# One pass for the convolution sum, another order and precision of weight groups, and a token-major down projection, in an eight-core hybrid decoder block

## The chip, the cores and the metric

One Trainium2 chip, all eight cores. Each core computes 128 of the 1024 tokens and reads every weight itself; nothing is exchanged. The metric is device microseconds of the slowest core.

## The reference

```python
h = rmsnorm(x, norm_mix)                       # x: 1024 tokens x 1024
proj = h @ w_in + b_in                         # 1024 -> 5 x 1024
val, gate, pool_in, gate_a, gate_b = split(proj)
u = causal_dwconv(val * sigmoid(gate), conv_dw_w, conv_dw_b)   # 31 taps
ya = silu(layernorm(u)) @ conv_w_out
yb = grouped(trailing_means(2, 4, 8, 16) - token, pool_w) * pool_scale
x = x + (sigmoid(gate_a) * ya + sigmoid(gate_b) * yb) @ mix_w_out
u = causal_dwconv(rmsnorm(x, norm_ffn) @ ffn_w_up, ...)        # 1024 -> 5632, 3 taps
a, g = split(u)
x = x + (gelu(a) * g) @ ffn_w_down             # 2816 -> 1024
return rmsnorm(x, norm_final)
```

## The kernel before

Activations lie channel-major: 128 channels on the partitions, tokens along the free axis. A core holds its 128 tokens with 32 earlier ones (T = 160) for the convolutions, N = 130 from the gates on.

The weights come as one stream of 124 groups of 128 x 1024 float32 (512 KB); the list `GROUPS` sets their order, and every engine walks it. SyncE (SP) loads two groups (a chunk) at a time into a ring of `RAW` = 9 chunks and reuses a slot when both its groups are free. Groups are named by kind and number: g and v (gate and value of the convolution, 8 each, in turns), p (pool input), b and a (gates), w (pool maps, 2), o (conv output), x (mix), u (up, 44), d (down, 22). 

A native group is multiplied in float32, eight matmuls from its raw slot, and its slot is free when TensorE is done with it. A split group (list `SPLIT`) is first cut into two bfloat16 halves: ScalarE copies the high half (L292, `high_halves`, `HI_AHEAD` = 9 groups ahead), VectorE subtracts to get the low half (L427, `lows`, `LO_AHEAD` = 6 ahead), and TensorE does three bfloat16 matmuls for each tile (L637 to L639). Its raw slot is free after the low half. Each engine runs its instructions in the written order, so a waiting high half holds up the evictions behind it.

Convolution: for each tile of 128 channels, ScalarE makes `ACT_TAPS` = 9 products (L362) into rows of their own, GpSimd makes the other 22 in one instruction (L598), VectorE sums the nine rows (L462) and then everything (L466). Two buffers are used in turns. LayerNorm statistics are matmuls with a constant matrix (`mean`, L628), before p6 and before b0. The silu and its bfloat16 halves stand at b3 and a0.

Mix: group x_c is the c-th slice of input channels, and all eight output tiles are summed over all x groups in three PSUM banks; the o and x groups alternate with a lag of 3. x1, its norm (L506, L382, L511, L301, L421, L518) and its halves follow after the last x. Down: the same, channel-major, eight 128-column float32 matmuls a group into two banks, d_p standing after u_{2p+7}. Six PSUM banks rotate for the outputs up to w, four from o on; TensorE waits until the bank's last content is evicted.

Of the kernel before, what the change touches and what calls it, by code (L numbers as in the profile page):

```python
# [9 lines left out]
EPS = 1e-6  # L10
CORES = 8
# [22 lines left out]
_cols = {}  # L34
_n = 0
for _name, _w in (("norm_mix", KT), ("b_in", 5 * KT), ("conv_w", KT * TAPS), ("conv_b", KT), ("ln_g", KT),
                  ("ln_b", KT), ("scale", KT), ("norm_ffn", KT), ("norm_final", KT), ("ffn_w", 2 * FT * FTAPS),
                  ("ffn_b", 2 * FT), ("edge", NG * EDGE), ("has_past", 1)):
    _cols[_name] = _n
    _n += _w  # L40
# [6 lines left out]
MIX_LAG, DOWN_LAG = 3, 3  # L47
GROUPS = [(kind, c) for c in range(KT) for kind in "gv"]
GROUPS += [(kind, c) for kind in "pba" for c in range(KT)] + [("w", c) for c in range(NG // 2)]
for _m in range(KT + MIX_LAG):  # L50
    GROUPS += [("o", _m)] if _m < KT else []
    GROUPS += [("x", _m - MIX_LAG)] if _m >= MIX_LAG else []
# [10 lines left out]
NATIVE = (AT["b", 0], AT["b", 1])  # L63
SPLIT = [n for n, (kind, c) in enumerate(GROUPS) if kind in "baoxu" and n not in NATIVE]
# [5 lines left out]
RING = 12  # L70

HI_AHEAD, LO_AHEAD = 9, 6
FR = 4

WARM, WARM_MEAN, WARM_NORM = 8, 2, 9


ACT_TAPS = 9
POOL_TAPS = TAPS - ACT_TAPS
CONV_COLS = (TAPS + 1) * N  # L80
# [9 lines left out]
MEAN_BEFORE = AT["p", 6]  # L90
DIFF_AT = AT["p", 5]
SQUARE_AT = AT["p", 6]
VAR_BEFORE = AT["b", 0]
STD_AT = AT["b", 1]
INV_AT = AT["b", 2]
SWISH_AT = AT["b", 3]
Z_SPLIT_AT = AT["a", 0]


def hi_step(n):  # L100

    return n - HI_AHEAD


def lo_step(n):

    return n - LO_AHEAD
# [29 lines left out]
def build(nc, x, par_in, stream, out):  # L137
# [9 lines left out]
    with ctx:  # L147
# [9 lines left out]
        def tiles(t, w):  # L157
# [3 lines left out]
        eps, mean_w = sb("eps", 1), sb("mean_w", P)  # L161
        xs_t, xg_t = sb("xs", KT * T), sb("xg", KT * T)
# [10 lines left out]
        sga_t, sgb_t = sb("sga", KT * N), sb("sgb", KT * N)  # L173

        shared = sb("shared", max(CONV_BUFS * CONV_COLS, 3 * KT * N + 3 * FR * OWN, 4 * KT * N))
# [4 lines left out]
        mg_hi_t, mg_lo_t = sb("mg_hi", KT * N, bf16), sb("mg_lo", KT * N, bf16)  # L180
        z_hi_t, z_lo_t = xg_t[:, 0:KT * N // 2].bitcast(bf16), xg_t[:, KT * N // 2:KT * N].bitcast(bf16)
        h2_hi_t, h2_lo_t = h_hi_t[:, 0:KT * N], h_lo_t[:, 0:KT * N]
        ps = ctx.enter_context(nc.psum_tensor("ps", [P, 8 * BANK], f32))

        xs, sq, xg, h_hi, h_lo, sig, glu = (tiles(t, T) for t in (xs_t, sq_t, xg_t, h_hi_t, h_lo_t, sig_t, glu_t))
        acc, sga, sgb, z, z_hi, z_lo, mg, mg_hi, mg_lo, x1, h2_hi, h2_lo = (
            tiles(t, N) for t in (acc_t, sga_t, sgb_t, z_t, z_hi_t, z_lo_t, mg_t, mg_hi_t, mg_lo_t, x1_t, h2_hi_t, h2_lo_t))
        conv = [tiles(shared[:, i * CONV_COLS:i * CONV_COLS + (POOL_TAPS + 1) * N], POOL_TAPS + 1) for i in range(CONV_BUFS)]
        conv_rows = [tiles(shared[:, i * CONV_COLS + (POOL_TAPS + 1) * N:(i + 1) * CONV_COLS], N) for i in range(CONV_BUFS)]
        pool_in, sums, pooled = tiles(pool_t, PT), tiles(sum_t, PT), tiles(mean_t, N)  # L190
        up_conv, prod = tiles(up_t, OWN), tiles(prod_t, OWN)

        x1_sq, hg, ln_sq = mg, z, tiles(shared[:, 3 * KT * N:4 * KT * N], N)
        x2, x2_sq, res = acc[:, :, 0:OWN], mg[:, :, 0:OWN], sga[:, :, 0:OWN]
# [7 lines left out]
        def mix_acc(m):  # L202
            return bank(MIX_BANK + m // MIX_PER_BANK, m % MIX_PER_BANK * N, N)

        def down_acc(m):
            return bank(DOWN_BANK + m // DOWN_PER_BANK, m % DOWN_PER_BANK * OWN, OWN)

        def par1(name, i=0):
            return par[:, _cols[name] + i:_cols[name] + i + 1]
# [9 lines left out]
        def windows(t, k):  # L219

            return bass.AP(tensor=t.tensor, offset=t.offset, ap=[t.ap[0], [1, t.shape[-1]], [1, k]])

        def over_tiles(t, k):
            return t.unsqueeze(1).broadcast_to([P, k, t.shape[-1]])

        par_loaded, first_loaded, out_stored, root_ready = sems("par_loaded", "first_loaded", "out_stored", "root_ready")
# [5 lines left out]
        sig_table, sig_made, sig_done, glu_done, conv_a, conv_p, added_part, added = sems(  # L232
            "sig_table", "sig_made", "sig_done", "glu_done", "conv_a", "conv_p", "added_part", "added")
# [4 lines left out]
        mix_bank_done, down_bank_done = sems("mix_bank_done", "down_bank_done")  # L238
        ya_done, mg_done, mg_hi_done, mg_lo_done = sems("ya_done", "mg_done", "mg_hi_done", "mg_lo_done")
        x1_done, x1_sqd, n2_mean, n2_std, n2_inv, x1_gained, h2_done, h2_hi_done, h2_lo_done = sems(  # L240
            "x1_done", "x1_sqd", "n2_mean", "n2_std", "n2_inv", "x1_gained", "h2_done", "h2_hi_done", "h2_lo_done")
        tap2_done, tap1_done, tap0_done, gelu_done, prod_done = sems(
# [22 lines left out]
        def _(sp):  # L265
            for i, (k0, k1) in enumerate(HALVES):
                sp.dma_start(xs_t[:, k0 * T:k1 * T], x[:, k0 * T:k1 * T]).then_inc(x_loaded[i], 16)
# [18 lines left out]
        def _(act):  # L286
# [7 lines left out]
            def high_halves(n):  # L294
                for m in SPLIT:
                    if hi_step(m) == n:
                        high_half(m)
# [490 lines left out]
```

## Time and profile before

| what | value |
|---|---|
| median of 3 runs (lowest to highest) | 255.03 us (253.93 to 255.13) |
| profiled execution | 254.21 us, of which the span of the slowest core is 252.4 us |
| spans of the eight cores | 249.8 to 252.4 us |
| TensorE, VectorE, ScalarE, GpSimd busy | 90%, 77%, 62%, 37% of the span |
| DMA | 66.90 MB read and written, mean 265 GB/s |

The span is counted from the first to the last instruction of the core. In a row of instructions, `xN` is their number (a float32 matmul is recorded as two), and the part in brackets is idle time before the group with what ended it. The share of busy time is a mean over stages with different limits.

### The profile page before, as it was taken

The numbers are of one execution on the slowest core, as the hardware profiler recorded it, in microseconds if no ns is written. First come the engines' busy times: TensorE is split into PE (matmuls) and PEld (weight loads), VectorE is DVE, ScalarE is ACT, GpSimd is POOL, SyncE is SP. The second block draws the span as 40 slices with busy tenths as digits, with TensorE's granted clock in tenths as the row PEclk, the third lists the DMA queues.
The fourth block names the chain that finished last, engine by engine and source line by source line (L and its number), as shares of the span: only waits on it lengthen the run. The fifth ranks groups of instructions, "written<-read, shape, count | busy, mean of one in ns | idle before, by whom it ended". The sixth has DMA issues, their size and how long they took to land.

```text
span 252.4 us, 6516 instructions; the slowest of 8 cores (249.8 to 252.4 us)
## 1 busy us (share of the span) xinstructions
PE 226.1 (90%) x2694; PEld 223.1 (88%) x2694; DVE 195.0 (77%) x277; ACT 157.4 (62%) x307; POOL 92.6 (37%) x62
## 2 busy tenths in 40 slices
PE   7699999999089958999986799999999999999990
PEld 7599999998089958999975699999999999999980
DVE  0643999999999927989998779987886877865243
ACT  3058656656826999968775489765756757632420
POOL 0009999999966200006330002413232242230100
PEclk9979999999859997999997999999999999999997
DMA  6999999999924599979999995599999999950002
GB/s 147 270 334 317 347 323 334 322 326 341 323 103 145 188 247 334 328 295 300 286 336 325 351 330 219 182 286 326 328 331 339 331 338 338 336 213 0 3 0 83
DMA packets 10589, 66.90 MB, mean 265 GB/s; under 512 B 1088, under 2 KB 2112, under 8 KB 2752
## 3 DMA queue, kind: packets, MB, share of 16 engines
q1 hardware_dynamic: 10560, 66.50, 80.9%
q8 instruction: 21, 0.34, 0.6%
q14 instruction: 8, 0.07, 0.1%
HBM read 65.97 MB, written 0.52 MB: 263 GB/s over the span
## 4 chain that ended last, share of the span: by engine, by line
PE 57%; DVE 24%; issue 8%; ACT 7%; DMA 2%; DVEq 0%; ACTq 0%
PE ps L634 24%; PE ps L637 9%; PE ps L639 9%; PE ps L638 9%; DVE w_lo L427 8%; DVE shared L462 7%; PE ps L628 5%; DVE acc L466 3%; DMA xs<-in_x 2%; ACT shared L335 1%; DVE rstd L421 1%; ACT w_hi L292 1%; DVE glu L451 1%; ACT L353 1%; DVE shared L499 1%
## 5 line engine op out<-in xcount | busy, mean ns | idle before, releaser
L427 DVE TENSOR_TENSOR w_lo<-raw,w_hi 128x1024 bf16<-128x1024 f32 x74 | 91.1, 1251 | 6.3 <-ACT w_hi L292 6.3
L637 PE MATMUL ps<-h_lo,w_hi 128*128 128x130 bf16 x464 | 81.5, 222 | 4.8 <-ACT sgb L353 3.5
L638 PE MATMUL ps<-h_hi,w_hi 128*128 128x130 bf16 x464 | 81.4, 221 | 0.0
L639 PE MATMUL ps<-h_hi,w_lo 128*128 128x130 bf16 x464 | 81.4, 221 | 0.0
L292 ACT ACTIVATE w_hi<-raw 128x1024 bf16<-128x1024 f32 x74 | 77.2, 1054 | 1.3 <-DMA raw<-in_stream 1.2
L634 PE MATMUL ps<-xg,raw 128*128 128x160 f32 (+2 forms) x416 | 58.4, 305 | 2.5 <-DVE xg L441 2.4
L634 PEld LDWEIGHTS ps<-xg,raw 128*128 128x128 f32 x416 | 57.9, 200 | 3.1 <-issue 3.1
L619 POOL TENSOR_TENSOR shared<-shared 128x128 f32<-128x128 f32 x22 | 24.4, 1110 | 82.5 <-DVE shared L534 54.5
L598 POOL TENSOR_TENSOR shared<-glu,par 128x2860 f32<-128x2860 f32 x8 | 47.3, 6003 | 18.2 <-DVE glu L451 18.2
L637 PEld LDWEIGHTS ps<-h_lo,w_hi 128*128 128x128 bf16 x464 | 45.7, 98 | 5.6 <-issue 4.8
L534 DVE SCALAR_TENSOR_TENSOR shared<-ps,par,shared 128x128 f32<-128x128 f32 x88 | 30.6, 349 | 21.5 <-ACT shared L400 20.0
L638 PEld LDWEIGHTS ps<-h_hi,w_hi 128*128 128x128 bf16 x464 | 45.8, 99 | 0.2
L639 PEld LDWEIGHTS ps<-h_hi,w_lo 128*128 128x128 bf16 x464 | 45.5, 98 | 0.0
L634 PE MATMUL ps<-shared,raw 128*128 128x128 f32 x352 | 43.4, 278 | 0.0
L634 PEld LDWEIGHTS ps<-shared,raw 128*128 128x128 f32 x352 | 40.8, 192 | 0.0
L400 ACT ACTIVATE shared<-ps,par 128x128 f32<-128x128 f32 x44 | 20.1, 457 | 32.1 <-PE ps L639 32.0
L362 ACT ACTIVATE shared<-glu,par 128x130 f32<-128x130 f32 x72 | 23.5, 401 | 17.4 <-DVE glu L451 17.4
L466 DVE TENSOR_REDUCE acc<-shared 128x130 f32<-128x2990 f32 x8 | 26.1, 3268 | 1.2 <-DVE shared L462 0.5
L607 POOL TENSOR_TENSOR mg_lo<-shared,mg_hi 128x130 bf16<-128x130 f32 x8 | 8.0, 1005 | 40.0 <-ACT mg_hi L375 40.0
L462 DVE TENSOR_REDUCE shared<-shared 128x130 f32<-128x1170 f32 x8 | 18.8, 2345 | 0.0
L628 PE MATMUL ps<-shared,mean_w 128*128 128x130 f32 (+2 forms) x64 | 12.3, 364 | 3.4 <-ACT shared L382 2.3
L628 PEld LDWEIGHTS ps<-shared,mean_w 128*128 128x128 f32 x64 | 11.4, 260 | 4.1 <-ACT shared L382 2.5
(79 smaller groups left out, 230.4 us busy)
## 6 DMA issues: line engine op xcount, KB each, us to landing
raw<-in_stream SPq DMA_DIRECT2D x61, 1024.0 KB, 13.6
raw<-in_stream SPq DMA_DIRECT2D x2, 512.0 KB, 9.5
xs<-in_x SPq DMA_DIRECT2D x2, 320.0 KB, 4.2
out<-sga SPq DMA_DIRECT2D x2, 256.0 KB, 2.6
par<-in_par SPq DMA_DIRECT2D x1, 292.5 KB, 6.3
```

The costliest lines, as they stand in the source:

```text
L292: act.activation(half_of(w_hi, n), raw_of(n), ACT.Copy).then_inc(hi_done, 1)
L427: vec.tensor_tensor(half_of(w_lo, m), raw_of(m), half_of(w_hi, m), ALU.subtract).then_inc(lo_done, 1)
L462: vec.tensor_reduce(conv[m % CONV_BUFS][:, :, POOL_TAPS], conv_rows[m % CONV_BUFS].rearrange("p k n -> p n k"), mybir.AxisListType.X, ALU. ...
L466: vec.tensor_reduce(acc[:, m, :], conv[m % CONV_BUFS], mybir.AxisListType.X, ALU.add).then_inc(added, 1)
L534: vec.scalar_tensor_tensor(up_conv[:, c % (2 * FR), :], place((kind, c), OWN, k), par1("ffn_w", f * FTAPS + k), up_conv[:, c % (2 * FR), : ...
L598: pool.tensor_tensor(conv[c % CONV_BUFS][:, :, 0:POOL_TAPS], windows(glu[:, c, ACT_TAPS:ACT_TAPS + N], POOL_TAPS), over_tiles(w, N), ALU.m ...
L619: pool.tensor_tensor(prod[:, p % FR, :], up_conv[:, (c - 1) % (2 * FR), :], up_conv[:, c % (2 * FR), :], ALU.mult).then_inc(prod_done, 1)
L628: mm = nc.tensor.matmul(dst, mean_w[:, :], src[:, k, :], start=i == 0, stop=i == KT - 1)
L634: return nc.tensor.matmul(dst, raw_of(n)[:, j * P:(j + 1) * P], x[0], start=start, stop=stop, skip_group_check=shared)
L637: nc.tensor.matmul(dst, hi, x_lo, start=start, stop=False, skip_group_check=shared)
L638: nc.tensor.matmul(dst, hi, x_hi, start=False, stop=False, skip_group_check=shared)
L639: return nc.tensor.matmul(dst, lo, x_hi, start=False, stop=stop, skip_group_check=shared)
```

## The change

- Convolution: `ACT_TAPS` 9 -> 12. ScalarE and GpSimd write their products into one buffer, laid out token by token with the 31 taps side by side (each write is 31 floats, 124 bytes, from the one before), and VectorE sums once over 31. GpSimd's inner loop goes over tokens, not taps.
- Order and precision: the b gates come ahead of p and are all native; p3 to p7 are split; a6 and a7 come after the pool maps; all o come ahead of all x; x is native, by output tile; every second d (even numbers) is native, the odd ones split. 76 groups are split instead of 74.
- Mix by output tile: x1, its square, its share of the mean and its un-normed bfloat16 halves are made tile by tile. u0 to u2 are multiplied with un-normed input and scaled afterwards (`UNNORMED` = 3).
- Down: the product tile is the stationary operand and the weights move, 512 columns a matmul; the result is token-major. x1 is added to it by eight matmuls with the identity. The final norm is then a sum along the free axis with one factor for each token, and the output is stored token-major.
- Start: g0 is multiplied with un-normed input and scaled; parameters are loaded after the first weights.
- Looking ahead: `RING` 12 -> 13 split slots; for the first u and d groups the high halves stand up to 17 and the low halves up to 15 groups ahead. A 512 KB load of the final gain stands ahead of the chunk of u0.

```diff
+GROUPS += [(kind, c) for kind in "bp" for c in range(KT)] + [("a", c) for c in range(KT - 2)]
+GROUPS += [("w", c) for c in range(NG // 2)] + [("a", c) for c in range(KT - 2, KT)]
+GROUPS += [(kind, c) for kind in "ox" for c in range(KT)]
...
-NATIVE = (AT["b", 0], AT["b", 1])
-SPLIT = [n for n, (kind, c) in enumerate(GROUPS) if kind in "baoxu" and n not in NATIVE]
+NATIVE = [AT["b", c] for c in range(KT)] + [AT["p", c] for c in range(3)] + [AT["x", c] for c in range(KT)] + [AT["d", c] for c in range(0, FT, 2)]
+SPLIT = [n for n, (kind, c) in enumerate(GROUPS) if kind in "bpaoxud" and n not in NATIVE]
...
-RING = 12
+RING = 13
+MOST_AHEAD = 17
-ACT_TAPS = 9
+ACT_TAPS = 12
...
+def lead(n, usual, most):
+
+    if n < FFN_FROM:
+        return usual
+    return max(usual, most - (n - FFN_FROM) * 2 // 3)
...
+for _i, _g in enumerate(SPLIT):
+    _hi = max(_hi, _g - lead(_g, HI_AHEAD, MOST_AHEAD), SPLIT[_i - RING] + 1 if _i >= RING else _hi)
+    _lo = max(_lo, _g - lead(_g, LO_AHEAD, MOST_AHEAD - 2), _hi)
+    HI_STEP[_g], LO_STEP[_g] = _hi, _lo
...
-                    pool.tensor_tensor(conv[c % CONV_BUFS][:, :, 0:POOL_TAPS], windows(glu[:, c, ACT_TAPS:ACT_TAPS + N], POOL_TAPS),
-                                       over_tiles(w, N), ALU.mult).then_inc(conv_p, 1)
+                    pool.tensor_tensor(conv[c % CONV_BUFS][:, :, ACT_TAPS:TAPS].rearrange("p n k -> p k n"),
+                                       windows(glu[:, c, ACT_TAPS:ACT_TAPS + N], POOL_TAPS),
+                                       w.unsqueeze(2).broadcast_to([P, POOL_TAPS, N]), ALU.mult).then_inc(conv_p, 1)
...
+            def down(n, c, x):
+
+                for h in range(DOWN_BANKS):
+                    if n in NTH_SPLIT:
...
+                        nc.tensor.matmul(down_acc(h), x_lo, hi, start=False, stop=False, skip_group_check=True)
+                        nc.tensor.matmul(down_acc(h), x_hi, hi, start=False, stop=False, skip_group_check=True)
+                        mm = nc.tensor.matmul(down_acc(h), x_hi, lo, start=False, stop=c == FT - 1, skip_group_check=True)
+                    else:
+                        mm = nc.tensor.matmul(down_acc(h), x[0], half(raw_of(n), h), start=False, stop=c == FT - 1,
+                                              skip_group_check=True)
```

ScalarE around the last a gate, before (L355 evicts a gate, L292 makes a high half, `raw_loaded8` is the chunk slot it waits for; the last L355 here is a7, and the L292 around it belong to the o and x groups):

```order
L292 ACTIVATE w_hi<-raw 128x1024 [waits group_done,raw_loaded6]
L355 ACTIVATE sga<-ps,par 128x130 [waits group_done]
L292 ACTIVATE w_hi<-raw 128x1024 [waits group_done,raw_loaded6]
L292 ACTIVATE w_hi<-raw 128x1024 [waits group_done,raw_loaded7] x2
L375 ACTIVATE mg_hi<-shared 128x130 [waits mg_done]
L292 ACTIVATE w_hi<-raw 128x1024 [waits group_done,raw_loaded8]
```

The same place after (L320 makes a high half, L385 evicts a gate; the two rows L385 are a6 and a7):

```order
L320 ACTIVATE w_hi<-raw 128x1024 [waits group_done,raw_loaded5]
L320 ACTIVATE w_hi<-raw 128x1024 [waits group_done,raw_loaded6] x2
L385 ACTIVATE sg<-ps,head 128x130 [waits group_done]
L320 ACTIVATE w_hi<-raw 128x1024 [waits group_done,raw_loaded2]
L385 ACTIVATE sg<-ps,head 128x130 [waits group_done]
L320 ACTIVATE w_hi<-raw 128x1024 [waits group_done,raw_loaded2]
L320 ACTIVATE w_hi<-raw 128x1024 [waits group_done,raw_loaded3] x2
```

The eviction of a7 now stands behind the high half of u0, whose chunk (number 29, slot 2) is the thirtieth of the stream.

VectorE in the stretch of the o groups, after (L474 makes a low half, L553 clears the halo, L566 and L568 make the merged tile of one o group; before, from two o groups on, there were two low halves between neighbouring pairs):

```order
L532 SCALAR_TENSOR_TENSOR sg<-ps,par,sg 128x130 x4
L474 TENSOR_TENSOR w_lo<-raw,w_hi 128x1024 x2
L553 TENSOR_SCALAR sg<-sg,head 128x16x2
L566 TENSOR_TENSOR shared<-ps,sg 128x130
L568 TENSOR_TENSOR shared<-shared,sg 128x130
L474 TENSOR_TENSOR w_lo<-raw,w_hi 128x1024 x2
L566 TENSOR_TENSOR shared<-ps,sg 128x130
L568 TENSOR_TENSOR shared<-shared,sg 128x130
L474 TENSOR_TENSOR w_lo<-raw,w_hi 128x1024
```

The first merged tile waits for the last a gate (by L553), and the low halves of o7, u0 and u1 are queued between the first three.

VectorE in the convolution stage, before and then after (glu is the gated value of one tile, acc its sum):

```order
L451 SCALAR_TENSOR_TENSOR glu<-ps,par,sig 128x160
L462 TENSOR_REDUCE shared<-shared 128x130
L466 TENSOR_REDUCE acc<-shared 128x130
L451 SCALAR_TENSOR_TENSOR glu<-ps,par,sig 128x160
L462 TENSOR_REDUCE shared<-shared 128x130
```

```order
L494 TENSOR_TENSOR h_lo<-xg,h_hi 128x640 x2
L508 SCALAR_TENSOR_TENSOR glu<-ps,head,sig 128x160 x2
L514 TENSOR_REDUCE acc<-shared 128x130
L508 SCALAR_TENSOR_TENSOR glu<-ps,head,sig 128x160
L514 TENSOR_REDUCE acc<-shared 128x130
```

One sum stands where two stood.

## Rows read from the trace of the kernel before

**Rows 1.** The page: span, TensorE's busy time, and GB/s in 40 slices.
```profile
span 252.4 us, 6516 instructions; the slowest of 8 cores (249.8 to 252.4 us)
PE 226.1 (90%) x2694; PEld 223.1 (88%) x2694; DVE 195.0 (77%) x277; ACT 157.4 (62%) x307; POOL 92.6 (37%) x62
GB/s 147 270 334 317 347 323 334 322 326 341 323 103 145 188 247 334 328 295 300 286 336 325 351 330 219 182 286 326 328 331 339 331 338 338 336 213 0 3 0 83
```

**Rows 2.** Stretches: busy us (and instructions) of each engine, PEclk, DMA share, GB/s.
```profile
0.00:12.30 12.30, 8.39 (x32) 7.74 (x33) 4.40 (x12) 2.62 (x4) 0.44 (x6) 1.00 0.79 203
23.00:59.00 36.00, 35.92 (x272) 35.70 (x270) 35.36 (x20) 20.83 (x67) 36.00 (x7) 1.00 1.00 331
```

**Rows 3.** Who waited for whom, TensorE: us in total, times, longest.
```profile
PE ps L628 <- DVE acc L466: 7.5, 2, 5.5
PE ps L637 <- ACT sgb L353: 3.5, 1, 3.5
```

**Rows 4.** Groups by line, convolution stage: busy us, mean ns of one, idle before.
```profile
L598 POOL TENSOR_TENSOR shared<-glu,par 128x2860 f32<-128x2860 f32 x8 | 47.3, 6003 | 18.2 <-DVE glu L451 18.2
L466 DVE TENSOR_REDUCE acc<-shared 128x130 f32<-128x2990 f32 x8 | 26.1, 3268 | 1.2 <-DVE shared L462 0.5
L362 ACT ACTIVATE shared<-glu,par 128x130 f32<-128x130 f32 x72 | 23.5, 401 | 17.4 <-DVE glu L451 17.4
L462 DVE TENSOR_REDUCE shared<-shared 128x130 f32<-128x1170 f32 x8 | 18.8, 2345 | 0.0
```

**Rows 5.** Instructions in order of time, the first tiles: start us, us.
```profile
18.67 0.38 DVE L451 SCALAR_TENSOR_TENSOR glu<-ps,par,sig 128x160 f32<-128x160 f32 x1 [3.68 <-PE ps L634]
19.09 1.67 ACT L362 ACTIVATE shared<-glu,par 128x130 f32<-128x130 f32 x5 [2.17 <-DVE glu L451]
...
23.02 0.38 DVE L451 SCALAR_TENSOR_TENSOR glu<-ps,par,sig 128x160 f32<-128x160 f32 x1 [3.96 <-PE ps L634]
```

**Rows 6.** Instructions of ScalarE in order of time, b stage.
```profile
95.21 1.05 ACT L292 ACTIVATE w_hi<-raw 128x1024 bf16<-128x1024 f32 x1
96.16 0.36 ACT L353 ACTIVATE sgb<-ps,par 128x130 f32<-128x130 f32 x1
96.41 1.05 ACT L292 ACTIVATE w_hi<-raw 128x1024 bf16<-128x1024 f32 x1
```

**Rows 7.** The chain that ended last: start us, us, what.
```profile
113.06 1.13 DVE w_lo L427
...
139.91 0.38 ACT std L301
...
144.65 0.23 PE ps L637
154.68 1.84 PE ps L634 x16
159.24 1.84 PE ps L634 x16
```

**Rows 8.** Groups by line, o stage and FFN.
```profile
L427 DVE TENSOR_TENSOR w_lo<-raw,w_hi 128x1024 bf16<-128x1024 f32 x74 | 91.1, 1251 | 6.3 <-ACT w_hi L292 6.3
...
L534 DVE SCALAR_TENSOR_TENSOR shared<-ps,par,shared 128x128 f32<-128x128 f32 x88 | 30.6, 349 | 21.5 <-ACT shared L400 20.0
...
L499 DVE TENSOR_TENSOR shared<-shared,sgb 128x130 f32<-128x130 f32 x8 | 2.4, 295 | 0.3
...
L497 DVE TENSOR_TENSOR shared<-ps,sga 128x130 f32<-128x130 f32 x8 | 2.3, 282 | 0.0
```

**Rows 9.** The tail in order of time: start us, us.
```profile
243.10 0.69 DVE L543 TENSOR_TENSOR acc<-ps,shared 128x512 f32<-128x512 f32 x1 [5.08 <-PE ps L634]
243.83 0.63 ACT L413 ACTIVATE shared<-acc 128x512 f32<-128x512 f32 x1 [4.86 <-DVE acc L543]
...
248.05 1.29 DVE L551 TENSOR_TENSOR sga<-sga,rstd 128x512 f32<-128x512 f32 x2
```

**Rows 10.** The output's issue row: KB each, us to landing.
```profile
out<-sga SPq DMA_DIRECT2D x2, 256.0 KB, 2.6
```

More of the change, by code:

```diff
@@ L200, in place, with down_acc, half @@
             return bank(BANK_OF[o], a, w)
[L202 to L206, printed above, removed]
+        def down_acc(h):
+            return bank(DOWN_BANK + h, 0, BANK)
+        def half(t, h):
+            return t[:, h * BANK:(h + 1) * BANK]
+        ident = par[:, _cols["ident"]:_cols["ident"] + P]
         def par1(name, i=0):
-            return par[:, _cols[name] + i:_cols[name] + i + 1]
+            t = head_t if name in ("norm_mix", "b_in", "has_past") else par
+            return t[:, _cols[name] + i:_cols[name] + i + 1]
         def raw_of(n):
@@ L278, in _ @@
                              stream[c * P:(c + 1) * P, a:]).then_inc(raw_loaded[c % RAW], 16)
-            for i, (k0, k1) in enumerate(HALVES):
-                sp.wait_ge(res_done, i + 1)
-                sp.dma_start(out.rearrange("p (k n) -> p k n", k=KT)[:, k0:k1, :], res[:, k0:k1, :]).then_inc(out_stored, 16)
-            sp.wait_ge(out_stored, 16 * len(HALVES))
+                if c == 0:
+                    sp.dma_start(par[:, :], par_in).then_inc(par_loaded, 16)
+            for h, done in enumerate((res_v, res_a)):
+                sp.wait_ge(done, 1)
+                sp.dma_start(out[:, h * BANK:(h + 1) * BANK], half(res, h)).then_inc(out_stored, 16)
+            sp.wait_ge(out_stored, 16 * DOWN_BANKS)
         @block.scalar
@@ L309, in _ @@
             act.activation(sq[:, k0:k1, :], xs[:, k0:k1, :], ACT.Square).then_inc(sq_a, 1)
+            for k in range(k0, k1):
+                act.activation(xu[:, k, :], xs[:, k, :], ACT.Copy, scale=par1("norm_mix", k)).then_inc(x_gained_a, 1)
             act.wait_ge(root_ready, 1)
@@ L494, in _ @@
                 lows(n)
+                if n == MIX_FROM:
+                    vec.wait_ge(sga_done, KT)
+                    vec.wait_ge(yb_done, KT)
+                    vec.tensor_scalar(halo, halo, par1("has_past"), None, ALU.mult).then_inc(halo_done, 1)
+                    vec.wait_ge(halo_done, 1)
+                if kind == "x":
+                    vec.wait_ge(group_done, n + 1)
+                    vec.tensor_tensor(x1[:, c, :], place((kind, c), N), xs[:, c, T - N:T], ALU.add).then_inc(x1_done, 1)
+                    vec.wait_ge(x1_done, c + 1)
+                    vec.tensor_scalar(hg[:, c, :], x1[:, c, :], par1("norm_ffn", c), None, ALU.mult).then_inc(x1_gained, 1)
+                    for k in range(max(0, c - 1), c + (c == KT - 1)):
+                        vec.wait_ge(hu_hi_done, k + 1)
+                        vec.tensor_tensor(hu_lo[:, k, :], hg[:, k, :], hu_hi[:, k, :], ALU.subtract).then_inc(hu_lo_done, 1)
                 if kind == "o":
@@ L544, in _ @@
-            vec.wait_ge(x2_done, len(HALVES))
-            for k in range(KT):
-                vec.tensor_scalar(res[:, k, :], x2[:, k, :], par1("norm_final", k), None, ALU.mult).then_inc(x2_gained, 1)
-            invert(OWN, nf_std, nf_inv)
+            vec.wait_ge(gain_loaded, 16)
+            vec.wait_ge(x2_sqd, 1)
+            vec.tensor_scalar(sq_sum[:, 2:3], sq_sum[:, 0:1], 1.0 / DM, EPS, ALU.mult, ALU.add).then_inc(nf_part, 1)
+            vec.tensor_tensor(half(res, 0), down_acc(0), half(gain, 0), ALU.mult).then_inc(x2_gained, 1)
@@ L556, in _ @@
             pool.memset(mean_w[:, :], 1.0 / DM).then_inc(consts, 1)
+            pool.wait_ge(x_loaded[0], 16)
             pool.wait_ge(par_loaded, 16)
@@ L688, in _, with x1_tile @@
                 mm.then_inc(group_done, 1)
+            def x1_tile(k):
+                pe.wait_ge(x1_sqd, k + 1)
+                mm = nc.tensor.matmul(bank(STAT_BANK, 0, N), mean_w[:, :], x1_sq[:, k, :], start=k == 0, stop=k == KT - 1)
+                if k == KT - 1:
+                    mm.then_inc(n2_mean, 1)
+                nc.tensor.matmul(bank(DOWN_BANK + k // DOWN_PER_BANK, k % DOWN_PER_BANK * P, P), x1[:, k, TAIL:N], ident,
+                                 start=k % DOWN_PER_BANK == 0, stop=False, skip_group_check=True)
             for n in range(MIX_FROM, FFN_FROM):
```

339 lines of the change are left out of this document (185 added, 154 removed).

## The prediction, made before the changed kernel ran

> **What bounds the kernel now.** I first read the page: TensorE is busy 90% of 252.4 us, and the DMA slices stand near 330 GB/s wherever they are not cut off [rows 1]. So I looked for the stretches in which TensorE stands, and for what the weights allow. The reader should see three things.
>
> First, the waits of TensorE are few and long: 7.5 us for the last sums of the convolution and 3.5 us for a gate's eviction behind the silu [rows 3]. The sums are late because GpSimd needs 6.0 us for a tile and VectorE 2.35 + 3.27 + 0.38 = 6.0 us [rows 4, 5], while TensorE finishes a pair g, v in 23.02 - 18.67 = 4.35 us, 2.18 us a group [rows 5].
>
> Second, from one norm's square root to the first normed matmul of the FFN pass 144.65 - 139.91 = 4.74 us; after that TensorE never waits: a native d takes 1.84 us, three groups take 159.24 - 154.68 = 4.56 us, so a split u takes (4.56 - 1.84) / 2 = 1.36 us [rows 7].
>
> Third, DMA: in the first 12.3 us it moves 203 GB/s, so 2.5 MB, and then 331 GB/s at a busy share of 1.00 [rows 2]; that is 1.58 us for a group of 0.524 MB. It is below TensorE's 1.84 us for a native group and above its 1.36 us for a split one. TensorE bounds this kernel, with DMA close behind.
>
> **The change, part by part.** I walk to three milestones.
>
> *Start.* g0 no longer waits for the norm. Nothing else moves ahead of the first glu but that g0's 2.4 us, and ScalarE's sigmoid still stands behind the same table load, so I take glu0 at 18.67 - 2.2 = 16.5 us.
>
> *Convolution.* GpSimd: 19 x 130 = 2470 products instead of 2860, at its own rate 6.003 x 2470 / 2860 = 5.18 us. VectorE: 4030 values at 3.268 / 2990 us each (the contiguous sum) = 4.40 us, + 0.38. ScalarE: five taps take 1.67 us [rows 5], twelve 4.0, and under 0.7 us for the two sigmoid steps. GpSimd is last: 16.5 + 8 x 5.18 = 58 us, + 4.4 = 62.9 us for the last sum. By then TensorE has done the conv groups (35 us) and, with b now next, the eight native b (1.84 x 130 / 128 = 1.87 us each, 15 us): 12 + 50 = 62 us. The 7.5 us wait is gone; b in front hides it.
>
> The unknown price is that of the writes, 124 bytes apart. The nearest row is VectorE's strided read: L462 takes 2345 / 1170 = 2.00 ns an element, L466 1.09 [rows 4], a ratio of 1.83. Applied to GpSimd it is 9.5 us a tile; the lower bound is 5.18. I take 5.18, because GpSimd already needs 2.10 ns an element, twice VectorE, which leaves room to hide a write in; both ends go into the range. The Trainium skill, page "SBUF — State Buffer", section "Door 1: The DMA port swizzle (why `[64,N]` ≈ `[32,N]`)", speaks against this edit: accesses run at full speed only within one 16-byte line, and each step to another line pays. By that rule L462's ratio would hold for the new writes also, and the sum would be that of the strided rival below instead of mine; the trace agrees with the rule for VectorE's read (2.00 against 1.09 ns) and shows no strided write.
>
> *To w1.* From 63 us: three native p of 146 columns 3 x 2.10, five split ones 5 x 1.53, the variance 1.9, six a 8.2, two w 3.7, a6 and a7 2.7, o0 1.4: 63 + 31.9 = 95 us. ScalarE paces it (a high half and an eviction take 0.95 + 0.25 us [rows 6], plus silu and tables), so 96 to 97.
>
> *The wait that comes in its place.* ScalarE evicts a7 only after the high half of u0, whose chunk is the thirtieth. Its bytes: x 0.69 + parameters 0.34 + gain 0.52 + 60 x 0.524 = 33.0 MB. With 2.5 MB in 12.3 us and 331 GB/s afterwards it lands at 12.3 + 30.5 / 0.331 = 104.4 us; + 0.95 + 0.25 us, a7 is evicted at 105.7 us. DMA is bandwidth-bound here, so no earlier finish elsewhere helps. o1 needs a7's bank: TensorE stands for some 9 us, where before it had no stop at all. Behind that high half are queued the eviction, VectorE's halo step and all merged tiles. The reverse holds too: whatever the first half loses up to 9 us costs nothing.
>
> *o and x.* After a7 VectorE runs the halo step, eight merged pairs of under 0.58 us [rows 8] (0.55 net) and six low halves at 1.13 us [rows 7]: 0.3 + 4.4 + 6.8 = 11.5 us, to 117.2. TensorE's seven o take 9.5, so VectorE is last, and x0 ends at 117.4. Seven native x 13.1, six x1 tiles at two float32 matmuls of 0.23 us each 2.8: 133.3. The last tile's add, gain, high and low half are four instructions near 0.29 us and their signals, 1.7 us: u0 at **135.0 us**, where before it was at 144.65. Before, the o and x stretch had two low halves for each merged pair; x is native now and spares eight.
>
> *FFN.* 44 u x 1.36 = 59.8; 11 native d x 1.84 = 20.2 (the same 1024 columns); 11 split d of 6 x 512 = 3072 columns against the u's 24 x 130 = 3120, 1.34 each, 14.7. Sum 94.7 us, where before it was 66 / 3 x 4.56 = 100.3. To it comes a hold: the square root, inverse and four normed quarters keep their 4.74 us, and u0 to u2 cover only 4.1 of that and what precedes it; VectorE, free some 7 us after x7, then has two low halves, three scalings and eight taps (0.35 us each [rows 8]) before u7 may reuse the bank of u3. By that count u7 ends at x7 + 17.4 us and not 12.6: 4.5 us. FFN ends at 135.0 + 94.7 + 4.5 = **234.2**.
>
> DMA covers it: at 135 us it has filled the ring (18 groups ahead); the other 48 take 76 us. VectorE has, for six groups, five low halves and eight taps, 5 x 1.13 + 8 x 0.35 = 8.5 us against TensorE's 4 x 1.36 + 1.84 + 1.34 = 8.6: even, and the row of all low halves has 1.25 us [rows 8], which makes 9.1.
>
> *Tail.* Before, from 243.10 us to the end 9.3 us. Gone are the add 0.69, the mean by matmuls and the inverse of 128 columns. Left: square 0.63, root and inverse of one column (0.2 each, the least any instruction takes here), scale 0.65, store 2.6 and its issue, together 5.2 us [rows 9, 10].
>
> **Sum.** 234.2 + 5.2 = 239.4 us of span. The profiled execution had 254.21 around 252.4, so + 1.8 = 241.2; the median 255.03 lies 0.8 above that execution. I predict **242 us**.
>
> **The rivals.**
>
> *The a7 wait is small* (0.13). If DMA delivers sooner or banks give more room, VectorE's queue alone paces the o groups. Of the 9 us some 7 come back: 235 us. For it: slices up to 351 GB/s [rows 1]. Against: the stretch mean of 331 over 36 us.
>
> *The FFN is DMA-bound or VectorE-bound* (0.17). 66 groups at 1.58 us are 104.3, not 99.2: 247 us. For it: 8.6 us for six groups asks 366 GB/s, above what the slices hold; and the low halves at 1.25. Against: the full ring at its start, 18 groups, of which only 9 are needed.
>
> *Strided writes are dear* (0.07), the case on the other side. At 9.5 us a tile the convolution is 34.5 us longer; 9 us vanish in the a7 wait, 25 remain: 267 us. It turns slower than before at (255 - 242 + 9) / 8 = 2.75 us over 5.18, so from 7.9 us a tile. For it: L462. Against: the room above.
>
> *The change does not do what it says* (0.05): float32 rounds of 512 columns or the token-major sum take longer than counted, and the new order only moves waits; 255 us.
>
> My forecast has 0.58.
>
> **How the numbers follow.** A measurement tells this kernel from no change at about 0.5%, 1.3 us. The likeliest is 242; its own range is 238 to 246. To leave out no more than 0.2, the range takes in the two near rivals, with their own spread: 233 to 251. The first three cases, 0.88, are faster; of the last two 0.03 is no change and 0.09 slower.
>
> **What would show it.** GpSimd's product near 5.2 us and one sum near 4.4 us. No wait of TensorE for the last sum over 2 us. A high half on ScalarE waiting for DMA at 95 to 104 us, and TensorE waiting for a7's eviction for 6 to 10 us, probably with a lower granted clock after it. u0 near 135 us. TensorE waiting in u4 to u7 for VectorE for 3 to 6 us, then 8.6 us for six groups. A tail of 5 us. It goes wrong if the product takes over 7 us, if the split d is far from 1.34 us, or if ScalarE's high halves wait for DMA in the FFN.

## The result, and the profile after

The changed kernel takes 261.96 us (median of 5 runs, 261.23 to 273.27) beside 253.97 us of the kernel before (5 runs, 253.79 to 255.13): ratio 1.031, 95% interval [1.026, 1.037]. It is slower by 3%; 242 us were forecast, and a range of 233 to 251. Ratios leave out executions that a lower clock on one die made longer than the others of the same kernel, while medians take all: here the ratio rests on two of the five, and all five lie at 261.23 us or more.

The profiled execution spans 259.9 us. Before any wait is read, its cores have to be looked at one by one. The view gives for each core span and mean granted TensorE clock:

```profile
core 0: 245.5 us, clock 0.955
...
core 2: 255.7 us, clock 0.874
core 3: 259.9 us, clock 0.862
core 4: 259.2 us, clock 0.867
...
core 7: 244.5 us, clock 0.961
```

Eight cores run the same program, four of them 11 to 15 us longer than the others. They come as pairs 2/3 and 4/5, one of either die. Stretches of core 3 (columns: busy us and matmul records of TensorE, its granted clock, DMA share, GB/s):

```profile
13.00:14.00 1.00, 1.00 (x9) 1.00 0.98 311
14.00:15.00 1.00, 0.13 (x1) 0.83 1.02 328
...
20.00:30.00 10.00, 10.00 (x63) 0.81 0.99 321
...
160.00:170.00 10.00, 6.48 (x86) 0.75 0.98 341
170.00:180.00 10.00, 10.00 (x114) 0.87 0.43 156
180.00:190.00 10.00, 10.00 (x118) 1.00 1.00 332
```

and of core 0, where the start of the kernel is the same:

```profile
13.00:14.00 1.00, 1.00 (x10) 1.00 1.03 360
14.00:15.00 1.00, 0.56 (x5) 1.00 1.03 320
...
20.00:30.00 10.00, 10.00 (x76) 1.00 0.99 331
...
100.00:110.00 10.00, 1.30 (x13) 0.50 1.00 340
110.00:120.00 10.00, 10.00 (x143) 0.79 0.64 226
```

On core 3 the clock falls to 0.81 at 14 us, is still there at 160 us, and back at 1.00 by 180. At 0.81 a 10 us stretch holds 63 matmul records where core 0 has 76, so 0.83 of them. The busy column does not tell the reader this: both show 10.00 of 10.00.

The rest of the difference to the forecast is read on core 0, which never has that clock. GpSimd's product and VectorE's sum on the page, for [rows 4]:

```profile
L658 POOL TENSOR_TENSOR shared<-glu,par 128x2470 f32<-128x2470 f32 x8 | 37.9, 4731 | 19.0 <-DVE glu L508 19.0
L514 DVE TENSOR_REDUCE acc<-shared 128x130 f32<-128x4030 f32 x8 | 34.7, 4342 | 0.7 <-POOL shared L658 0.7
```

Its waits (us in total, times, longest), for [rows 3]:

```profile
ACT w_hi L320 <- DMA raw<-in_stream: 24.7, 14, 13.8
...
PE ps L698 <- ACT sg L385: 13.6, 1, 13.6
```

and its chain from w1 to the first norm of the FFN (start us, us, what), for [rows 7]:

```profile
91.37 0.38 SPq L301
91.80 15.41 DMA raw<-in_stream
...
108.20 0.36 ACT sg L385
...
121.03 5.42 PE ps L695 x48
...
139.49 0.36 ACT std L329
```

The 7.5 us wait for the last sums is gone. TensorE finishes o0 at 95.1 us and stands 13.6 us for a7's eviction (13.6 to 14.8 us on the four cores at full clock), which stands behind the high half of a chunk that lands at 107.2 us. The same two places of the chain on core 3, where the clock is 0.81:

```profile
99.69 4.35 PE ps L695 x32
...
104.53 0.37 SPq L301
104.94 12.65 DMA raw<-in_stream
...
118.59 0.36 ACT sg L385
...
153.80 0.36 ACT std L329
```

w1 ends at 99.69 + 4.35 = 104.0 us, where core 0 had 90.9 (89.73 + 1.15); TensorE then waits 10.3 us for a7; a7's eviction is 118.59 - 108.20 = 10.4 us later than on core 0, the norm 153.80 - 139.49 = 14.3 us, the end 259.9 - 245.5 = 14.4 us. All of the loss against core 0 is made ahead of the FFN. After it nothing more is added, although the clock is low for another 20 us (to about 174 us): there VectorE's first low halves and scalings pace TensorE, not its own clock.

### The profile page after: what moved, and what is told of

Read it like the earlier page. It is cut to its first block, busy times and chain, and to the rows that moved or that the text cites. A ratio compares the mean times of both kernels' runs of the same rounds, so it can differ in the third digit from the quotient of the medians.

```text
span 259.9 us, 5930 instructions; the slowest of 8 cores (243.9 to 259.9 us)
## 1 busy us (share of the span) xinstructions
PE 236.2 (91%) x2358; PEld 214.7 (83%) x2358; DVE 190.3 (73%) x276; ACT 171.7 (66%) x347; POOL 87.6 (34%) x65
## 4 chain that ended last, share of the span: by engine, by line
PE 80%; DMA 10%; DVE 4%; ACT 3%; issue 1%; SPq 1%; ACTq 0%; DVEq 0%
PE ps L695 32%; PE ps L698 11%; PE ps L699 11%; PE ps L700 11%; DMA raw<-in_stream 10%; PE ps L712 8%; PE ps L710 2%; PE ps L709 2%; PE ps L708 2%; PE ps L689 2%; DVE w_lo L474 1%; ACT w_hi L320 1%; DVE shared L596 1%; PE ps L773 1%; PE ps L776 1%
## 5 line engine op out<-in xcount | busy, mean ns | idle before, releaser
L474 DVE TENSOR_TENSOR w_lo<-raw,w_hi 128x1024 bf16<-128x1024 f32 x76 | 93.5, 1252 | 1.2 <-ACT w_hi L320 1.2
L320 ACT ACTIVATE w_hi<-raw 128x1024 bf16<-128x1024 f32 x76 | 79.1, 1046 | 15.1 <-DMA raw<-in_stream 14.9
L698 PE MATMUL ps<-h_lo,w_hi 128*128 128x130 bf16 (+1 forms) x432 | 80.9, 229 | 3.5 <-DVE shared L596 2.5
L699 PE MATMUL ps<-h_hi,w_hi 128*128 128x130 bf16 (+1 forms) x432 | 81.0, 228 | 0.0
L700 PE MATMUL ps<-h_hi,w_lo 128*128 128x130 bf16 (+1 forms) x432 | 81.0, 229 | 0.0
L658 POOL TENSOR_TENSOR shared<-glu,par 128x2470 f32<-128x2470 f32 x8 | 37.9, 4731 | 19.0 <-DVE glu L508 19.0
L514 DVE TENSOR_REDUCE acc<-shared 128x130 f32<-128x4030 f32 x8 | 34.7, 4342 | 0.7 <-POOL shared L658 0.7
L698 PE MATMUL ps<-xg,w_hi 128*128 128x130 bf16 x88 | 19.3, 251 | 10.3 <-ACT sg L385 10.3
L712 PE MATMUL ps<-raw,shared 128*128 128x512 f32 x44 | 21.7, 616 | 0.0
L699 PE MATMUL ps<-xg,w_hi 128*128 128x130 bf16 x88 | 19.3, 252 | 0.0
L700 PE MATMUL ps<-xg,w_lo 128*128 128x130 bf16 x88 | 19.2, 251 | 0.0
L698 PEld LDWEIGHTS ps<-xg,w_hi 128*128 128x128 bf16 x88 | 10.1, 115 | 10.4 <-issue 10.4
L695 PE MATMUL ps<-shared,raw 128*128 128x130 f32 x128 | 18.2, 308 | 0.0
```

The lines of the kernel that those rows point to most:

```text
L320: act.activation(half_of(w_hi, n), raw_of(n), ACT.Copy).then_inc(hi_done, 1)
L474: vec.tensor_tensor(half_of(w_lo, m), raw_of(m), half_of(w_hi, m), ALU.subtract).then_inc(lo_done, 1)
L514: vec.tensor_reduce(acc[:, m, :], conv[m % CONV_BUFS], mybir.AxisListType.X, ALU.add).then_inc(added, 1)
L658: pool.tensor_tensor(conv[c % CONV_BUFS][:, :, ACT_TAPS:TAPS].rearrange("p n k -> p k n"), windows(glu[:, c, ACT_TAPS:ACT_TAPS + N], POOL_ ...
L695: return nc.tensor.matmul(dst, raw_of(n)[:, j * P:(j + 1) * P], x[0], start=start, stop=stop, skip_group_check=shared)
L698: nc.tensor.matmul(dst, hi, x_lo, start=start, stop=False, skip_group_check=shared)
```

## The experiments

In this section "a pair at 0.81" is a pair of neighbouring cores (0/1, 2/3, 4/5, 6/7) whose mean granted clock over an execution is below 0.93; such a pair has "fallen". "Free" cores are the others, and a free execution has no fallen pair. The changed kernel has no free execution. The runs are from three chips: the repeat of the pause from one, the pause after the first group, the turned product and the native d from another (the second chip below), all others from a third (the first chip below); for the first five executions of the changed kernel the chip is not known.

### The pause at the start

The first question was what brings the clock down. In before TensorE stood 2.35 to 4.00 us between the mean and g0, which needs the normed x; now g0 waits only for its weights. That wait is not gone everywhere: in the profiled execution it was 0 to 2.06 us, the longest on core 2, which fell.

```profile
10.11 0.40 PE L695 MATMUL ps<-sg,raw 128*128 128x160 f32 x1 [2.06 <-DMA raw<-in_stream]
```

The edit makes it a pause of 2.3 us on every core:

```diff
+                        pe.wait_ge(normed, 1)    # ahead of g0's output tile
```

> One wait is added to the changed kernel: TensorE starts g0 only when the first quarter is normed, so that it stands for about 2 us after the mean, as in the kernel before; nothing else moves. Theory S (the start): the granted clock of some cores fell to 0.81 at 14 us because TensorE now goes into the projections at full clock with no gap; then no core shows 0.81, and the median is 246 to 248 us. Theory L (the load of the changed kernel as a whole trips it, wherever it starts): some cores still show a mean clock of 0.86 to 0.87 and the median stays at 260 to 263 us. Theory A (the 10 us wait for a7 and the rest are the loss, the clock only follows): 260 to 263 us too.

247.46 us median (6 runs), ratio 0.970 [0.966, 0.974] to before: an edit that only makes TensorE wait 2.3 us makes the kernel 14 us faster. One pair of 24 is at 0.81, where theory S had none. The free cores' median is 244.2 us with the wait and without, so the wait itself costs nothing.

The other thing that precedes g0 is the row of warming matmuls.

```diff
-WARM = 8
+WARM = 0
```

> The changed kernel without the eight warming matmuls at its start (WARM = 0), so that TensorE is at the lower of its two clock levels when the mean and g0 begin. Theory S: the projections start at a granted clock of 0.50, no core shows 0.81, 246 to 249 us. Theory L: 0.81 on some cores all the same, 260 to 264 us.

260.42 us median, but from 247.6 to 262.25 over 7 runs, 5 of 28 pairs at 0.81: less often than the changed kernel, still in 5 executions of 7, and one pair is enough since the slowest core counts. The run did not do what it was made for: g0 did not start at half speed on all cores. Its sixteen records took 2.44 us on four cores of the profile, as with warming, and 2.80 to 4.37 us on the other four.

The kernel before with nothing but the early g0:

> The kernel before with the start of the changed one alone: g0 is multiplied with un-normed input right after the mean and scaled afterwards. Theory S: some cores at 0.81, slower than before, 258 to 268 us. Theory L and theory A: no 0.81, the same as before or up to 2 us faster, 251 to 254 us.

255.95 us (14 runs), ratio 0.997 [0.992, 1.001]. No theory had both more fallen pairs and the same time: 15 of 56 pairs fall, against 7 of 68 in the executions of before beside it, but it costs little. The fallen cores have 254.3 us, the free ones 249.6; only one execution, with two pairs low to the end (mean clock 0.81 and 0.83), took 271.7. GpSimd and VectorE set the pace of that kernel's first half, so TensorE's clock is mostly hidden behind them. The edit is also a weak test of the pause, because g0 still waited 1.40 to 3.98 us for its weights.

Was the first batch of the changed kernel a chance? The same kernel once more:

> The changed kernel itself, unedited, on this chip beside the others. Theory S: most executions with one or two pairs of cores at 0.81 for a part of the span, 260 to 263 us; if the lower clock belongs to the chip on which it was first measured, 247 us.

262.14 us (8 runs), 14 of 32 pairs. With the first five runs, 24 of 52 pairs and 13 of 13 executions. One pair of its profile, 2/3, fell only after 20 us, at work that is full on both sides of the step (core 2):

```profile
19.00:20.00 1.00, 1.00 (x9) 1.00 1.05 352
20.00:21.00 1.00, 1.00 (x9) 0.85 0.99 344
21.00:22.00 1.00, 1.00 (x8) 0.81 1.02 336
```

And the kernel with the pause once more, on another chip:

> The changed kernel with the pause ahead of the first group, the same kernel as before, on another day of the chip. Theory (the pause is what keeps the cores at the full granted clock at the start): pairs of cores at 0.81 stay rarer than in the changed kernel (24 in 52), at most about 5 in 24, the median between 247 and 249. Rival (the 1 in 24 of the first time was luck, and only how often a chip does this differs from one time to the next): 8 or more in 24 and a median near 261.

260.24 us median, 245.02 to 261.29 (8 runs); 7 of 32 pairs, 3 executions of 8 free of them, and these stand at 245.4 us (ratio 0.964 [0.960, 0.969]). Theory and rival both missed: 7 of 32 is far from the 1 in 24 of the first time, and whether it is rarer than without the pause this chip can't say, as the changed kernel did not run on it. The medians of such kernels say mostly how many executions were hit. Two stretches of this profile tell more than the count. Core 0 runs at full clock and falls:

```profile
14.00:15.00 1.00, 1.00 (x8) 1.00 1.05 352
15.00:16.00 1.00, 1.00 (x9) 0.91 0.96 303
16.00:17.00 1.00, 1.00 (x8) 0.81 1.03 352
```

Core 4 goes down to 0.50, the lower of the clock's two levels, behind the pause, comes back at 15 us, and stays at 1.00:

```profile
11.00:12.00 1.00, 1.00 (x7) 0.72 0.99 319
12.00:13.00 1.00, 1.00 (x5) 0.50 0.96 303
...
15.00:16.00 1.00, 1.00 (x9) 1.00 1.04 360
...
20.00:30.00 10.00, 10.00 (x76) 1.00 1.00 339
```

So I sorted the pairs of all 14 profiles of this case by what the clock column did in the first 18 us. In 32 pairs one core or both had such a spell at 0.50, and none of them fell to 0.81. In 24 pairs both cores had run at 1.00 throughout, and 10 of these fell, 9 of them by 16 us. In the profile of before all four pairs have the spell, in the two of the changed kernel one pair of eight. (Profiles with fallen cores are under-represented among the 14, so these counts are no rates.) Core 2 of before:

```profile
14.00:15.00 1.00, 1.00 (x5) 0.50 1.08 360
...
16.00:17.00 1.00, 1.00 (x7) 0.69 1.14 303
20.00:30.00 10.00, 10.00 (x76) 1.00 1.00 332
```

Of the six profiles with the pause, 19 of 24 pairs have such a spell; of the five with the changed start and no pause ahead of g0, 2 of 20. So the reading that fits is that the pause often puts a core through 0.50, where that costs nothing measurable, and that such a pair stays out of 0.81 afterwards. It is argued from this coincidence: no run set the spell by itself, and the kernel before with the early g0 had it in three of four pairs without the added pause. Where the pause leaves the clock at 1.00, a pair may still fall.

The matmuls say more than the column, which reads 1.00 until it first moves. The sixteen matmul records of the mean take 2.44 us when they run without a break at full speed. They took 4.14 to 4.86 us on one core or both of six of the 24 pairs without a spell (0/1 and 6/7 of the changed kernel, all four of the one without warming), so TensorE was slow there until 9 us or later. None of these six fell; 10 of the other 18 did.

Taken over all runs with the changed kernel's start, 31 of 164 pairs fell with the pause and 48 of 136 without it; on the first chip 9 of 76 against 31 of 92, on the second 15 of 56 against 7 of 24. Fewer pairs fell with the pause on one chip; on the other these runs show no such thing.

### The lead of the high and low halves

The a7 wait: does it come from chunks of u taken too far ahead of their use? The second change of order only:

```diff
-    _hi = max(_hi, _g - lead(_g, HI_AHEAD, MOST_AHEAD), SPLIT[_i - RING] + 1 if _i >= RING else _hi)
-    _lo = max(_lo, _g - lead(_g, LO_AHEAD, MOST_AHEAD - 2), _hi)
+    _hi = max(_hi, _g - HI_AHEAD, SPLIT[_i - RING] + 1 if _i >= RING else _hi)
+    _lo = max(_lo, _g - (8 if FFN_FROM <= _g < FFN_FROM + 8 else LO_AHEAD), _hi)
```

> High halves 9 groups ahead everywhere, low halves 8 ahead for the first eight FFN groups and 6 elsewhere, instead of up to 17 and 15: the high half of u0 no longer stands before the eviction of a7. The start is not touched. The wait of TensorE for a7 (10.3 to 13.6 us) goes to nearly nothing on every theory. Theory S and theory L: undisturbed cores end at 234 to 238 us instead of 244 to 245; the 0.81 cores stay, and the median is 250 to 255 us. Theory A: no core at 0.81, median 236 to 240 us. If DMA takes the gain back: undisturbed cores at 242 to 245 us.

248.98 us median of 8 runs, but 231.34 where no pair fell, and 228.0 us for free cores: 16.2 us less than the changed kernel's 244.2, and 6 to 10 less than forecast. TensorE's waits on a free core:

```profile
PE ps L695 <- DMA raw<-in_stream: 2.7, 2, 1.9
PE ps L698 <- DVE shared L596: 2.7, 1, 2.7
```

The wait for `sg L385` is gone. ScalarE still stands 13.1 us for the same kind of chunk, but a7's eviction is no longer queued behind it. Its chain:

```profile
91.31 14.96 DMA raw<-in_stream
106.29 1.07 ACT w_hi L320
...
123.50 0.38 ACT std L329
```

The chunk lands at 106.3 us, as before, and the norm is at 123.5 instead of 139.5. The wait's whole 13.6 us came back, and with it what TensorE loses at clock 0.50 behind it (108.7 to 114.3 us on core 0, half of 5.6): 16.4 together. 12 of 32 pairs were at 0.81; those cores take 246.8 us, 19 more than the free ones. The price of the low clock is higher here than the 14 us of the changed kernel; with the wait gone, less of it is hidden, as I read it.

Both together, then with a longer pause (the wait for `normed` at 4):

> Both edits together: TensorE waits for the first normed quarter before g0, and the shorter lead. Theory S (the start decides whether cores fall to 0.81): most executions have no core at 0.81 and end near 231 us (undisturbed cores 226 to 230 us); one in six may still have a pair near 247. Rival L: as with the shorter lead alone, seven executions in eight at 249 us.

> As the one before, but g0 waits for all four normed quarters, 1.2 us more. Theory S: no execution, or at most one, with cores at 0.81; near 232 us. If the gap has nothing to do with it: 249 us in most executions.

244.03 us median for the first (231.33 to 249.27, 7 runs; 6 of 28 pairs), ratio 0.907 [0.903, 0.911]; 232.37 us for the second (231.88 to 249.85, 6 runs; 2 of 24 pairs), ratio 0.909 [0.905, 0.913]. Free executions stand at 231.4 and 232.1 us. The second has the best median of this case, 22.8 us below the 255.13 us of before beside it. The longer pause costs under 1 us and the count is again lower, but 6 against 2 pairs is too few to rank the two; theory S had at most one hit execution, and there were two.

The pause after the first group instead of ahead of it:

```diff
-                        pe.wait_ge(normed, 1)    # ahead of g0's output tile
...
-   ... quarter_ready(normed) if n == 1 else None)
+   ... (lambda k: (h_hi_done, 2)) if n == 1 else None)
```

> The changed kernel with the shorter lead of lows, and a pause of TensorE after the first group of output tiles instead of ahead of it: the second group waits until the vector engine has the second half of h. Theory (the uninterrupted start at the full granted clock is what brings pairs of cores to 0.81 near 14 us, wherever the pause lies): pairs at 0.81 are as rare as with the pause ahead of the first group, at most about 2 in 24 (shorter lead alone: 12 in 32), the median near 232, cores at full clock near 228 to 229. Rival (it matters that the first group itself comes after the pause): pairs as often as with the shorter lead alone, at least 8 in 24, the median near 249.

248.72 us median (6 runs), 230.22 at the lowest; 7 of 24 pairs. Inconclusive: the wait was 0 to 1.28 us in the profile, and no core shows a spell at 0.50. It was hardly a pause.

### The convolution alone

Before, with the sum in one pass and nothing else:

> The kernel before with the one-pass convolution sum alone (12 products on ScalarE, 19 on GpSimd, one sum). A tile falls from 5.93 to 4.9 us, the last sum comes some 8 us sooner, and the 7.5 us wait in the p stage moves ahead with it: 245 to 249 us where no core is at 0.81. Theory P (the lower clock costs only where TensorE bounds): a pair at 0.81 now costs more than the 3 to 4 us that it costs in the kernel before, up to 8.

244.93 us (7 runs), ratio 0.957 [0.953, 0.961]. The waits of its TensorE:

```profile
PE ps L631 <- DMA raw<-in_stream: 5.0, 1, 5.0
PE ps L634 <- ACT sgb L352: 3.5, 1, 3.5
```

The 7.5 us wait of [rows 3] is gone. This part of the change is worth 10 us by itself, and needs no other order of groups. Its free cores take 241.1 us, 3 less than the 244.2 of the whole changed kernel: as it stands, the other parts of the change give nothing, because the a7 wait takes their gain; with the shorter lead they are worth 13 us (228.0). Theory P missed on the high side: in the execution with one ordinary fallen pair, that pair took 254 to 255 us, 14 more than the other cores, though 8 was the most forecast. In before such a pair costs 4 to 5, which fits the reading that the convolution hid the clock there. (One execution, with two pairs low to the end, took 274.)

The price of the token-by-token product, by undoing it in the version with pause and shorter lead:

```diff
-  pool.tensor_tensor(conv[c % CONV_BUFS][:, :, ACT_TAPS:TAPS].rearrange("p n k -> p k n"),
+  pool.tensor_tensor(conv[c % CONV_BUFS][:, :, ACT_TAPS:TAPS],
...
-                                       w.unsqueeze(2).broadcast_to([P, POOL_TAPS, N]), ALU.mult).then_inc(conv_p, 1)
+                                       over_tiles(w, N), ALU.mult).then_inc(conv_p, 1)
```

> The changed kernel with the pause and the shorter lead, and GpSimd's product of the convolution written as before the change, with the 19 taps contiguous, the sum still in one pass over them. The changed order took 4.73 us a tile where 5.2 was forecast from smaller products. If the order of writing costs nothing, the product takes 4.7 us a tile again and cores at full clock stand at 227.8. If contiguous taps cost what they seemed to before, 5.2 us or more (up to 6.0, the price of the product before), then the convolution's last tile is 4 to 10 us later; with TensorE bound elsewhere by up to 5 us the whole would be 0 to 5 us longer.

GpSimd's product on the page, taps contiguous:

```profile
L658 POOL TENSOR_TENSOR shared<-glu,par 128x2470 f32<-128x2470 f32 x8 | 41.5, 5201 | 15.7 <-DVE glu L508 15.4
```

and with the writes spread, as changed:

```profile
L658 POOL TENSOR_TENSOR shared<-glu,par 128x2470 f32<-128x2470 f32 x8 | 37.6, 4774 | 19.4 <-DVE glu L508 19.4
```

5.20 against 4.77 us: the product with spread writes is 8% cheaper, not dearer. The edit turned the whole inner loop, though: it now runs over 19 taps and not over 130 tokens, and reads a new weight at each step. So what the spread write costs by itself is not shown; together with the other loop over tokens it costs less than contiguous taps. By these figures the last product is 8 x 0.43 = 3.4 us later; free cores take 229.4 us against 227.8, so 1.6 more, and the median is 248.8 (7 runs, 6 of 28 pairs), ratio 0.911 [0.903, 0.919].

### Split or native d

```diff
-... + [AT["d", c] for c in range(0, FT, 2)]
+... + [AT["d", c] for c in range(FT)]
```

> The changed kernel with the pause and the shorter lead, and all the d tiles of the FFN taken as float32, none split. Cores at full clock stand at 227.8 with half of them split. If TensorE alone sets the FFN stage, six groups cost about 9.0 us instead of 8.5, over some 10 such sets 5 us: cores at full clock near 233. Rival (TensorE waits for DMA or for the vector engine there, and fewer splits free the vector engine): 227 to 229, no change.

Free cores 232.6 us against 227.8, so 4.8 us, as TensorE alone would make it. The chain with half of the d split:

```profile
156.52 1.77 PE ps L712 x4
165.02 1.77 PE ps L712 x4
```

and with all of them native:

```profile
153.74 1.77 PE ps L712 x4
158.23 1.77 PE ps L712 x4
```

8.50 us for six groups, and 2 x 4.49 = 8.98. The median, 254.26 us, is that of a kernel of which 4 executions in 7 were hit (9 of 28 pairs); ratio of the others 0.923 [0.914, 0.932]. The 227.8 us are from the first chip, these from the second.

## Why the prediction was wrong

**The step that failed: all durations at the full granted clock.** Every term of the sum (2.18 us a conv group, 1.87 a native b, 1.36 a split u) was read from a profile in which that clock was 1.00, and the forecast took it over for a kernel with another start. No rival had another clock; the text named a lower one only after the a7 wait. In its place stood a clock of 0.81 on two to six of the eight cores, in the profile from 14 to about 174 us. It cost 14 us (257.9 us for fallen cores against 244.2 for free ones, medians over five executions), and some pair had it in every one of 13 executions. What fell with it is a second sentence of the forecast, that "whatever the first half loses up to 9 us costs nothing". On core 3 w1 was 104.0 - 90.9 = 13.1 us late, and the wait for a7 gave back only 13.6 - 10.3 = 3.3 of it (on core 2, where it was 7.1 us, 6.5), because the chunk is late too. SyncE issues its loads in order: the chunk before u0's waits for w1's slot, the final gain comes behind it (104.53 and 91.37 us in the two chains), then u0's chunk, which lands 12.7 and 15.4 us after its issue. I had its landing from bytes alone. On core 0 DMA is busy all the time until then (share 0.99), so bytes decide; on core 3 the share is 0.58 from 100 to 110 us, so the ring does. Without the low clock the kernel takes 245.0 to 247.8 us, as the free executions with a pause or without warming show: inside the range, faster than before by 3 to 4%. The sign of the result hangs on this step. What lets a pair fall stays open; the experiments above show only what goes with it.

What stood in the profile of before was TensorE's idle time ahead of g0 and the spell at 0.50 behind it. The prediction booked the first as 2.4 us gained and did not name the second; that removing them could cost anything, no row of that profile showed.

**Start.** The first glu came at 15.83 us on core 0 (16.5 forecast), 0.7 us early.

**Convolution.** The product took 4.73 us, not 5.18: that was the price of contiguous taps, which 5.20 confirms to 0.02 us; the turned loop saved 0.45 us more. The sum took 4.34, 4.40 forecast. The last sum ended at 54.69 + 4.35 = 59.0 us, 3.9 earlier than 62.9 (by its own terms that forecast adds up to 62.3). The rival of dear writes, 9.5 us a tile, is dead. The Trainium skill, page "SBUF — State Buffer", section "Door 1: The DMA port swizzle (why `[64,N]` ≈ `[32,N]`)", has each access that crosses to another 16-byte line pay a penalty. If GpSimd's spread writes paid one, it was smaller than what the turned loop gained (4.77 against 5.20 us).

**To w1.** The 96 to 97 us of the forecast take in a6, a7 and o0, so they are compared with the end of o0: 108.70 - 13.60 = 95.1 us on core 0. w1 itself ended at 89.73 + 1.15 = 90.9 us. From the start of p (62.1 us) to the end of o0 it took 33.0 us, 31.9 by the terms for TensorE alone. The 1 to 2 us gained vanished in the wait, as the text had it.

**The wait in its place.** Right in place, chain and bank; too small, 13.6 us for 9. The chunk landed at 107.2, not 104.4 us, and a7 was evicted 2.9 us later than forecast. The stretches of core 0 say why:

```profile
0.00:12.30 12.30, 8.84 (x49) 8.06 (x50) 4.18 (x10) 4.32 (x9) 0.44 (x6) 1.00 0.84 214
12.30:107.20 94.90, 80.71 (x817) 79.93 (x815) 74.90 (x65) 73.04 (x174) 49.68 (x26) 0.95 0.99 332
```

The rate was as forecast (332 against 331 GB/s), but until it landed 12.3 x 0.214 + 94.9 x 0.332 = 34.1 MB had moved, not 33.0. The likely reason is that later chunks, issued meanwhile, share the engines; 1.1 MB are 3.4 us at that rate, and the faster first 12.3 us gave some of it back. The other part of the longer wait is o0's end, 1.4 us before 96.5. That the time is lost here and not hidden anyway, the shorter lead shows: 16.2 us come back.

**o and x.** The seven o ran from 108.7 to 121.0 us, 12.3 instead of 9.5, because of the lower clock behind the wait: 0.50 until 114 us. The forecast named that clock as a sign but gave it no term, and had VectorE last here; TensorE was. x0 ended at 122.8 us (117.4): 2.9 us from the later eviction, 2.5 from this. The x groups gave 1.5 us back, and u0 began at 138.9 us (135.0).

**FFN.** From u0 to the last matmul at 240.2 it took 101.3 us; 94.7 + 4.5 = 99.2 forecast. Six groups: 8.51 us (8.6). The hold measured 101.3 - 11 x 8.51 = 7.7 us by that pace, of which 5.0 us stand as TensorE's waits for VectorE (2.8 and 2.2). Behind the hold neither DMA nor VectorE became the bound: that rival is dead, and the run with all d native confirms TensorE as the bound from the other side.

**Tail.** 245.5 - 240.2 = 5.3 us (5.2).

The sum on core 0: 239.4 forecast, + 3.9 to u0, + 2.1 FFN, + 0.1 tail = 245.5 us. On core 3, which counts, 14.4 more.

## What to carry to other kernels

Look at the granted clock behind every idle time of TensorE that a change shortens, and put a case with a lower clock among the rivals when a stretch will be dense on all cores; price it by the stretches in which TensorE is last (3 to 5 us here where the convolution's engines set the pace, 14 to 19 where TensorE did, for a clock that came back near 174 us). Compare cores of one execution before comparing kernels: four cores at 244 us in a kernel of 262 say that the program is not what is slow. And an eviction queued behind a prefetch on an engine that runs its instructions in order waits for a transfer that it doesn't need: the lead of a prefetch is also a delay for what stands behind it.

## What the runs showed of the hardware

- A third level of the granted clock, 0.81, beside 1.00 (2.4 GHz) and 0.50 (1.2 GHz). On the four fallen cores of the changed kernel it began between 14.0 and 14.5 us and was over near 174 us. A wait of TensorE of 10.3 us in between (mean clock 0.60 from 110 to 120 us) did not end it. Not every fall ends there: in one of the five executions cores 2 and 3 had a mean clock of 0.817 and 0.814 and took 271.2 and 267.6 us, and in before pairs with means of 0.81 to 0.82 took 268 to 272 us beside free cores at 251.
- It comes in pairs of cores: both of a pair fall, on either die. In all executions of this case 92 dies had a fallen pair; in 65 of them the other pair stayed free, in 27 it fell too. The Trainium skill, page "TensorE: Matmul & The Clock Gate", section "What's actually happening", has a limiter of the peak current that takes a whole die to 13/16 of the clock once three of its cores run dense matmuls, and advises to budget with that. The level agrees (0.81). The extent mostly does not: in 65 of 92 cases two cores of the die stayed free, and in 49 executions of before beside these runs 22 of 196 pairs were hit, though TensorE is busy for 90% of the span on it. Budgeting all of before at that clock would have made it slower than it is.
- A spell at 0.50 in the first 18 us and a fall to 0.81 excluded each other in 56 pairs of 14 profiles (32 with a spell, 0 falls; 24 without, 10 falls). That is a coincidence of clocks, not an experiment on it: what in the load brings the fall about, why 14 of the 24 did not fall (six of them had slow matmuls early on), and why one chip gave 1 of 24 and another 7 of 32 for one kernel, stays open. Other data in the tensors or fewer cores were not tried.
- GpSimd took 4.77 us for 2470 products with an inner loop over 130 tokens and writes 124 bytes apart, and 5.20 us with an inner loop over 19 contiguous taps.
